# The first norm's token root moved from x to the results of the projections

**Profile.** The page is one execution under the profiler, slowest core; times in us unless marked ns, Lnnn a source line. Parts: engine busy times, 40 slices in busy tenths (PEclk is TensorE's granted clock), DMA queues, the critical chain, the costliest instruction groups (busy, mean ns, idle before and its releaser), DMA issues.

```text
span 843.3 us, 8132 instructions; the slowest of 8 cores (820.5 to 843.3 us)
## 1 busy us (share of the span) xinstructions
PE 743.2 (88%) x3212; PEld 599.2 (71%) x3212; DVE 611.8 (73%) x556; ACT 530.8 (63%) x465; POOL 1.4 (0%) x6
## 2 busy tenths in 40 slices
PE   1699889899999999998998889989999876796894
PEld 1488768688888887876867678878796564574673
DVE  4796673778787766969407986778758877887896
ACT  3554674757676768585717764656648666676772
POOL 0000000000000000000000000000000000000000
PEclk9988778788888887999999889988988999999998
DMA  8945144322858818495415784486869999999980
GB/s 213 317 116 197 56 157 161 107 75 84 275 201 266 277 44 285 160 323 186 156 51 183 266 296 169 136 263 233 290 235 338 309 338 333 346 339 340 331 316 25
DMA packets 34006, 185.38 MB, mean 220 GB/s; under 512 B 5872, under 2 KB 8304, under 8 KB 15024
## 3 DMA queue, kind: packets, MB, share of 16 engines
q1 hardware_dynamic: 33600, 184.45, 64.6%
q10 hardware_dynamic: 368, 0.41, 0.4%
HBM read 184.32 MB, written 0.52 MB: 219 GB/s over the span
## 4 chain that ended last, share of the span: by engine, by line
PE 56%; DMA 14%; DVE 14%; ACT 10%; SPq 3%; issue 3%; DVEq 0%; ACTq 0%
PE ps L1060 56%; DVE wlo L651 6%; DMA raw<-in_slab_o_mla 5%; ACT whi L360 5%; DMA raw<-in_slab_out 4%; DMA raw<-in_slab_m_lru 2%; SPq L335 2%; DMA xraw<-in_xt 2%; DVE more_lo L651 1%; DVE xc L703 1%; SPq L319 1%; DMA raw<-in_slab_m_mla 1%; ACT rr L429 1%; ACT L429 1%; ACT mult L426 1%
## 5 line engine op out<-in xcount | busy, mean ns | idle before, releaser
L651 DVE TENSOR_TENSOR wlo<-raw,whi 128x2048 fp32r<-128x2048 f32 (+2 forms) x169 | 307.9, 1853 | 69.2 <-ACT whi L360 64.8
L360 ACT ACTIVATE whi<-raw 128x2048 fp32r<-128x2048 f32 (+2 forms) x169 | 257.7, 1559 | 41.6 <-PE ps L1060 10.5
L1060 PE MATMUL ps<-h,whi 128*128 128x512 f32 (+1 forms) x672 | 231.9, 429 | 12.2 <-DVE wlo L651 9.4
L1060 PEld LDWEIGHTS ps<-h,whi 128*128 128x128 f32 (+1 forms) x672 | 140.7, 211 | 47.7 <-DVE wlo L651 11.2
L1060 PE MATMUL ps<-h,wlo 128*128 128x512 f32 (+1 forms) x336 | 143.7, 428 | 0.0
L651 DVE TENSOR_TENSOR more_lo<-more_raw,whi 128x2048 fp32r<-128x2048 f32 x36 | 81.1, 2289 | 17.3 <-ACT whi L360 17.1
L1060 PE MATMUL ps<-whi,h 128*128 128x512 f32 x272 | 86.4, 436 | 3.5 <-DVE wlo L651 3.0
L1060 PE MATMUL ps<-wlo,h 128*128 128x512 f32 x272 | 83.4, 425 | 0.0
L1060 PEld LDWEIGHTS ps<-h,wlo 128*128 128x128 f32 (+1 forms) x336 | 70.5, 210 | 16.2
L360 ACT ACTIVATE whi<-more_raw 128x2048 fp32r<-128x2048 f32 x36 | 67.8, 1909 | 22.0 <-DMA more_raw<-in_slab_o_mla 14.3
L1060 PEld LDWEIGHTS ps<-whi,h 128*128 128x128 f32 x272 | 56.2, 213 | 19.5 <-DVE wlo L651 7.7
(11 more groups left out here) (229 smaller groups left out, 975.9 us busy)
## 6 DMA issues: line engine op xcount, KB each, us to landing
raw<-in_slab_u SPq DMA_DIRECT2D x40, 512.0 KB, 6.2
raw<-in_slab_g_lru SPq DMA_DIRECT2D x16, 1024.0 KB, 6.6
raw<-in_slab_m_lru SPq DMA_DIRECT2D x16, 1024.0 KB, 7.6
raw<-in_slab_g_mla SPq DMA_DIRECT2D x16, 1024.0 KB, 6.5
raw<-in_slab_m_mla SPq DMA_DIRECT2D x16, 1024.0 KB, 7.2
more_raw<-in_slab_o_lru SPq DMA_DIRECT2D x10, 1024.0 KB, 16.4
more_raw<-in_slab_ple_gate SPq DMA_DIRECT2D x10, 1024.0 KB, 30.9
more_raw<-in_slab_o_mla SPq DMA_DIRECT2D x9, 1024.0 KB, 32.5
```

The source lines that it names most:

```text
L360: act.activation(high_of(s, 0, widths[s]), loaded(s, 0, widths[s]), ACT.Copy).then_inc(hi_ready, 1)
L651: dve.tensor_tensor(low_of(s, 0, widths[s]), loaded(s, 0, widths[s]), high_of(s, 0, widths[s]).bitcast(F32), ALU.subtract).then_inc(lo_rea ...
L1060: return pe.matmul(o, l, r, start=start, stop=stop, skip_group_check=True)
```

**Starting point.**

| what | before |
|---|---|
| median time, three runs | 838.33 us |
| profiled execution, span of the slowest core | 843.3 us |
| PE busy | 743.2 us (88%) |
| DVE busy | 611.8 us (73%) |
| ACT busy | 530.8 us (63%) |
| DMA, mean rate over the span | 220 GB/s |

**Task.**

```python
def rms_norm(x, g):
    y = x * lax.rsqrt(jnp.mean(x * x, axis=-1, keepdims=True) + EPS)
    return y * g

h = rms_norm(x, attn_norm[l])              # 512 tokens x 2048
z = h @ w_in[l]
q_lat, kv_lat, k_rope_raw, g_mla, u_lru, g_lru, m_mla, m_lru = jnp.split(z, IN_SPLITS, axis=-1)
# q_lat and kv_lat go through norms of their own; k_rope_raw is rotated;
# u_lru goes through a causal convolution over four tokens, then two block
# projections with sigmoids, then the scan; the g_ and m_ columns are gates
```

**Change tried.** x is loaded in quarters between the first slabs. `h2` holds x times the norm's weights, without the root. Squares are taken and added in the loop over slabs, and their sums over the partitions stand in TensorE's order between the first slabs. The root of each token is worked out after `q(3)` and spread over the partitions at `u(1,1)`. VectorE multiplies each pair of u features in PSUM with it ahead of the convolution (eight pairs), and the rotary key as it leaves PSUM. Own projections (`q`, the four gates) are multiplied by `rs_mine`, a root per partition, as they leave PSUM. The `kv` latents keep their missing root until their own norm, which takes it into account. `turn_z("q")` and the column sums after it stand one slab later; `angles()` moves from ahead of the loop to `q(2)`.

```diff
 @block.sync
-            sp.dma_start(con[:], consts).then_inc(consts_landed, 16)
-            sp.dma_start(vec[:], vectors).then_inc(consts_landed, 16)
-            for n in range(KD // 2):
-                sp.dma_start(xraw[:, 2 * n:2 * n + 2], xt[:, 2 * n:2 * n + 2]).then_inc(x_landed[n], 16)
+            sp.dma_start(vec[:], vectors).then_inc(vec_landed, 16)
             for s, (what, i, j) in enumerate(order):
+                if what == "u" and i == 0:
+                    for n in (2 * j, 2 * j + 1):
+                        sp.dma_start(xraw[:, 2 * n:2 * n + 2], xt[:, 2 * n:2 * n + 2]).then_inc(x_landed[n], 16)
...
 @block.scalar
+                elif name == "q" or name in GATE_JOBS:
+                    act.wait_ge(mine_ready, 1)
+                    act.activation(z[:, 0:mine], src[:, 0:mine], ACT.Identity, scale=rs_mine[:, 0:1]).then_inc(z_act, 1)
...
+                act.wait_ge(u_scaled, p + 1)
...
             def high_tokens(n):
                 for k in range(4 * n, 4 * n + 4):
-                    act.wait_ge(h_ready, k + 1)
-                    act.activation(h2[:, :, k, 0], by_tile(xraw[:, k]), ACT.Copy).then_inc(h_hi, 1)
+                    if k % 2 == 0:
+                        act.wait_ge(x_landed[k // 2], 16)
+                    act.activation(h2[:, :, k, 0], by_tile(xraw[:, k]), ACT.Identity,
+                                   scale=vec[:, V_ATTN + k:V_ATTN + k + 1]).then_inc(h_hi, 1)
...
             for s in range(N):
-                if s > 1:
-                    split(s)
+                split(s)
...
-                if what == "u" and i == 0 and j:
-                    high_tokens(j)
+                if what == "u" and i == 0:
+                    squares(j)
+                if what == "q" and j < 3:
+                    high_tokens(j + 1)
+                if key == ("q", 0, 3):
+                    root(small[:, 1, 0:4], small[:, 0, 0:4], 1)
...
+                if key == ("u", 1, 1):
+                    act.wait_ge(spread_out, 1)
+                    act.activation(rsb[:], ps[:, 6], ACT.Copy).then_inc(rs_out, 1)
...
 @block.vector
+            def scaled_features(p):
+                dve.wait_ge(slab_used, at[("u", p, 3)] + 1)
+                if p == 0:
+                    dve.wait_ge(rs_out, 1)
+                both = ps[:, 2 * (p % 2):2 * (p % 2) + 2]
+                step(dve.tensor_tensor(both, both, rsb[:].rearrange("q (a n) -> q a n", a=1).broadcast_to([P, 2, S]), ALU.mult))
+                dve.sem_inc(u_scaled, 1)
+
             def conv(p):
+                scaled_features(p)
...
+                if what == "u" and i == 0:
+                    fold(j)
+                if what == "q" and j < 3:
+                    low_tokens(j + 1)
+                if key == ("q", 0, 2):
+                    angles()
+                if key == ("q", 0, 3):
+                    dve.wait_ge(sum_done, 1)
+                    token_roots(ps[:, 7, 0:4], D, 1, diag)
+                    step(dve.tensor_copy(rs4[:], small[:, 1, 0:4]))
...
 @block.tensor
+            def token_squares(n):
+                pe.wait_ge(x_folded, n + 1)
...
+                for t in range(2):
+                    ins = token_sums(ps[:, 7], sqx[:, 2 * n % 4, t], n == 0 and t == 0, n == 3 and t == 1)
+                ins.then_inc(sum_done if n == 3 else x_summed, 1)
...
+                if what == "u" and i == 0 and j or key == ("u", 1, 0):
+                    token_squares(j - 1 if j else 3)
                 if key == ("u", 1, 1):
+                    pe.wait_ge(diag_ready, 1)
+                    mm(ps[:, 7, 8:9], con[:, C_DUP:C_DUP + P], small[:, 3, 8:9], True, True).then_inc(mine_spread, 1)
+                    spread_tokens(ps[:, 6], diag)
+                if key == ("u", 1, 2):
                     turn_z("q")
```

More of the change, by code:

```diff
@@ L56 @@
 C_TWO, C_ID, C_DUP, C_SWAP, C_FREQ = 0, T, T + P, T + 2 * P, T + 3 * P
-C_FP, C_SIGN = C_FREQ + HR, C_FREQ + HR + 1
-N_CONST = C_SIGN + 1
+C_FP, C_SIGN, C_LAST = C_FREQ + HR, C_FREQ + HR + 1, C_FREQ + HR + 2
+N_CONST = C_LAST + 1
 RAW_COLS, HI_COLS = 6 * SLAB, 4 * SLAB
@@ L181, in trunk_layer @@
         smx = sb("smx", [P, 3, 4])
-        rs_own = sb("rs_own", [P, 1])
+        rs_own, rs_mine, rs4 = sb("rs_own", [P, 1]), sb("rs_mine", [P, 1]), sb("rs4", [P, 4])
+        rsb, sqx = sb("rsb", [P, S]), sb("sqx", [P, KD // 4, 2, S])
         AT_LRU = 2 * KD * S
@@ L198, in trunk_layer @@
         [xraw] = lay(AT_LRU, ("xraw", [P, KD, S], F32))
-        sqx, fold = lay(0, ("sqx", [P, KD, S], F32), ("fold", [P, KD // 2, S], F32))
         [diag] = lay(AT_G, ("diag", [P, 4, P], F32))
@@ L232, in trunk_layer @@
         x_landed = [sem(f"x_landed{n}") for n in range(KD // 2)]
-        (hi_ready, lo_ready, slab_used, dve_step, act_step, consts_landed, late_landed, pos_landed, mask_landed, xown_landed,
-         out_stored, ones_made, x_squared, x_folded, sum_done, var_ready, root_ready, diag_ready, spread_out, h_ready, h_hi, h_lo, sp_asked, sp_exp,
+        (hi_ready, lo_ready, slab_used, dve_step, act_step, consts_landed, late_landed, pos_landed, mask_landed, vec_landed, xown_landed,
+         out_stored, ones_made, x_squared, x_folded, x_summed, mine_ready, mine_spread, rs_out, u_scaled, sum_done, var_ready, root_ready, diag_ready, spread_out, h_ready, h_hi, h_lo, sp_asked, sp_exp,
          sp_ready, p_split, angle_ready, sin_ready, xc_started, xc_free, conv_done, xc_hi, xc_lo, ri_ready,
@@ L241, in trunk_layer @@
          norm_ready, folded, gate_ready, x2_ready) = map(sem, (
-            "hi_ready lo_ready slab_used dve_step act_step consts_landed late_landed pos_landed mask_landed xown_landed "
-            "out_stored ones_made x_squared x_folded sum_done var_ready root_ready diag_ready spread_out h_ready h_hi h_lo sp_asked sp_exp "
+            "hi_ready lo_ready slab_used dve_step act_step consts_landed late_landed pos_landed mask_landed vec_landed xown_landed "
+            "out_stored ones_made x_squared x_folded x_summed mine_ready mine_spread rs_out u_scaled sum_done var_ready root_ready diag_ready spread_out h_ready h_hi h_lo sp_asked sp_exp "
             "sp_ready p_split angle_ready sin_ready xc_started xc_free conv_done xc_hi xc_lo ri_ready "
@@ L335, in _ @@
                 sp.dma_start(loaded(s, 0, widths[s]), slabs[what][i, j]).then_inc(raw_landed[s % LANDED], 16)
-                if s == 1:
+                if s == 0:
+                    sp.dma_start(con[:], consts).then_inc(consts_landed, 16)
+                if s == 3:
                     sp.dma_start(kept[:], keep).then_inc(late_landed, 16)
@@ L438, in high_tokens, with squares @@
                 for k in range(4 * n, 4 * n + 4):
-                    act.wait_ge(h_ready, k + 1)
-                    act.activation(h2[:, :, k, 0], by_tile(xraw[:, k]), ACT.Copy).then_inc(h_hi, 1)
+                    if k % 2 == 0:
+                        act.wait_ge(x_landed[k // 2], 16)
+                    act.activation(h2[:, :, k, 0], by_tile(xraw[:, k]), ACT.Identity,
+                                   scale=vec[:, V_ATTN + k:V_ATTN + k + 1]).then_inc(h_hi, 1)
+            def squares(n):
+                for c in (2 * n, 2 * n + 1):
+                    if n > 1:
+                        act.wait_ge(x_summed, n - 1)
+                    act.activation(sqx[:, c % 4], xraw[:, 2 * c:2 * c + 2], ACT.Square).then_inc(x_squared, 1)
             act.dma_start(posi[:, 0:S], pos_keys.partition_broadcast(P)).then_inc(pos_landed, 16)
@@ L446, in _ @@
             act.activation(spt[:, 1], spt[:, 0], ACT.Exp, scale=-1.0).then_inc(sp_exp, 1)
[L447 to L452, removed]
             high_tokens(0)
-            act.wait_ge(late_landed, 32)
-            act.activation(pstat[:, :, 0:T], praw[:], ACT.Copy).then_inc(p_split, 1)
             def attention_exp(h):
@@ L465, in _ @@
             for s in range(N):
-                if s > 1:
-                    split(s)
+                split(s)
                 what, i, j = order[s]
                 key = (what, i, j)
-                if what == "u" and i == 0 and j:
-                    high_tokens(j)
+                if what == "u" and i == 0:
[4 more added lines that the diff above has]
+                    root(small[:, 1, 0:4], small[:, 0, 0:4], 1)
+                if key == ("u", 1, 0):
+                    act.wait_ge(late_landed, 32)
+                    act.activation(pstat[:, :, 0:T], praw[:], ACT.Copy).then_inc(p_split, 1)
+                if key == ("u", 1, 1):
+                    act.wait_ge(spread_out, 1)
+                    act.activation(rsb[:], ps[:, 6], ACT.Copy).then_inc(rs_out, 1)
                 for p in range(PAIRS):
@@ L481, in _ @@
                         spread(p)
-                if key == ("u", 1, 0):
+                if key == ("u", 1, 1):
                     evacuate("q")
-                if key == ("u", 1, 1):
+                if key == ("u", 1, 2):
                     act.wait_ge(turned, TURNED["q"])
@@ L530, in _ @@
                     gate_of("m_lru", sm_lru)
```

(65 more changed lines are left out.)

**Outcome.** Change in run time: +2.4%.

The changed kernel took 859.96 us in the median, against 837.62 us for the kernel before beside it: a ratio of 1.0242, 95% interval 1.0151 to 1.0332. It is slower by about 20 us. These are times of the slowest core. One of the four executions of the changed kernel, 884.52 us with cores 4 to 7 at a granted clock of 0.80 to 0.82, is left out of the ratio.

The account below looks back on a forecast made before the run. TensorE was taken as nearly always busy from 36 to about 320 us. The sum 18 - 6 - 8 - 3 - 1 gave no gain to speak of, with 1 to 3 us perhaps from hidden root wait: 836 us, between 823 and 847.

Parts of the forecast that it names:

- The first matmul 18 us earlier: At the kernel's start, needing only a quarter of x and 0.5 MB of weights: first matmul near 18 us, 18 us earlier.
- Given back ahead of `u(1,0)`: Before pair 1's first slab: 6 us for sums of squares, 8 us for root, sine's table and splits; start near 66 us.
- The spread and the pass ahead of the first convolution, 3 us: Ahead of the first convolution: the root's spread, its copy and the multiplication in PSUM cost about 3 us.
- Seven further multiplications hide under a full TensorE, 1 us in all: At the later pairs: seven multiplications cost VectorE 1.2 us each but hide under a full TensorE, 1 us in all.
- That TensorE was full: From 36 to about 320 us TensorE is nearly always busy, at a granted clock near 0.81.
- The way to slower that the prediction named: VectorE, 9.3 of 10 us busy, passes added passes through the gates' matmuls: some 2 us a pair, 852 us; over 2% slower, chance 0.11.

**Why the prediction was wrong.**

The main cause of the slowdown is the multiplication of each pair's features in PSUM, put on VectorE in series ahead of the convolution, with ScalarE's first tap waiting for it. Adding that alone, as a multiplication by ones, to the kernel before made it 855.49 us instead of 835.54; taking it alone out of the changed kernel made that 835.70 us.

- **The first matmul 18 us earlier.** Right: it came at 16.4 us instead of 35.3, averaged over the cores, and the first slab was done 19.0 us earlier.
- **Given back ahead of `u(1,0)`**, the first slab of the second pair of features: 6 us for the sums of squares and 8 us for the wait for the root, the sine's table and two splits. Near in sum: 66 us were forecast for its beginning, against 70 before. The slowest core began it at 66.11 us; averaged over the cores it was 63.9 against 69.9, so the lead was 6 us and not 4. The agreement of the parts is partly luck. Between the first slab and q(3), the last slab of the query latent, the lead fell by 6 us, as forecast, but through three groups of sums of squares and a gap on TensorE that was not forecast (busy for 7.79 us of the ten from 40 us on) while VectorE worked out the rotary angles. The wait from q(3) to `u(1,0)`, forecast as 8 us, took 7.0, with the fourth group of sums in it. With the angles back ahead of the loop the kernel took 858.19 us, no measurable gain, as the same work then delays the first matmul. Not in the sum: after 5.34 us without a matmul TensorE ran `u(1,0)` at a granted clock of 0.50, its lower level, between 66 and 70 us, and needed 8.2 us for it, where 6.0 were needed before.
- **The spread and the pass ahead of the first convolution, 3 us.** Near: averaged over the cores that convolution began 2.3 us earlier than before the change, where `u(1,0)` had begun 6.0 us earlier and ended 3.9 us earlier. Not in the sum was a loss behind it: from u(1,3) to the first slab behind q's norm the lead of 1.4 us became a lag of 2.2 us. With the pass taken out, the same 3.6 us were lost there (cores 0 to 3), so it belongs to the rest of the change; that the turn of q one slab later causes it was not tested.
- **Seven further multiplications hide under a full TensorE, 1 us in all.** This is the step that failed. Each costs VectorE 1.23 us of work, as priced, and 0.99 us more of waiting for ScalarE's first tap, which had been done ahead of time before the change and had no term in the sum; the low parts of the slabs behind it came 2.2 to 2.3 us later at every pair. Over seven pairs that is about 16 us where 1 was put down. By TensorE's last matmul of a slab, averaged over the cores, the lag behind the kernel before grew from 1.7 us at u(2,1), ahead of the second convolution, to 17.8 us at u(8,3), behind the last one, and stayed near 20 us to the end.
- **That TensorE was full.** It was read from the slowest core alone, whose granted clock was 0.79 in the window from 160 to 200 us: busy for 39.81 of 40 us. Even there it was busy for only 34.1 of the 40 us from 80 to 120 us. Another core of the same execution of the kernel before, in the window from 160 to 200 us:

```profile
core 0: us, PE busy (x) PEld busy (x) DVE busy (x) ACT busy (x) POOL busy (x), PEclk, DMA share, GB/s
160.00:200.00 40.00, 37.58 (x176) 30.21 (x174) 32.32 (x42) 24.26 (x27) 0.00 (x0) 1.00 0.20 66
```

TensorE's waits on that core that ended with a low part, between 110 and 400 us, before and after (us in all, times, longest):

```profile
PE ps L1060 <- DVE wlo L651: 19.1, 14, 3.3
...
PE ps L1097 <- DVE wlo L665: 30.4, 16, 3.5
```

At the full clock TensorE had 2.4 us of gaps in that window, and its waits for VectorE's low parts were 19.1 us before and 30.4 us after. On cores 0 to 5 they were 15.4 to 20.2 us before and 27.3 to 30.6 after; on cores 6 and 7, at the lower clock, only 12.2 and 9.2 before. So TensorE already waited for VectorE on most cores, and a delay of VectorE was passed on. Whether the pass would have hidden on cores at the lower clock was not tested: core 6 ran at 0.84 between 110 and 400 us before the change and at 0.94 after it.

- **The way to slower that the prediction named** (VectorE passes every added pass on through the gates' matmuls, some 2 us a pair, 852 us) is near what happened, at 2.2 to 2.3 us a pair, though the wait for ScalarE's first tap, 0.99 us of it, is not named there; slower by over 2% got a chance of only 0.11.

**What to carry to other kernels.**

A pass of 1.2 us that is put between two engines costs its own time and the hand-over as well: count what the engine behind it did ahead of time until then, and what stands behind the pass in the same queue. Place such a pass where its input is ready and nobody waits behind it; here the same work one slab earlier took 847.67 instead of 859.96 us. Read "TensorE is full" from a core at the full clock too, since a slowly clocked core hides the waits that the others have; the shares of the chain differ in the same way (VectorE 14% on the slowly clocked core, 23 to 30% on cores 0 to 5).

**What the runs showed of the hardware.**

The cores of one execution ran the same stretch at quite different granted clocks: 0.79 on core 6 and 1.00 on core 0 between 160 and 200 us of the kernel before. TensorE's busy share differed with it (39.81 and 37.58 of 40 us).

A change of ScalarE's table cost no more than its load. The timeline of ScalarE in the kernel after:

```profile
191.02 1.34 ACT L432 ACTIVATE mult<-rr,sp 128x512 f32<-128x512 f32 x2
192.37 1.28 ACT L435 ACT_TABLE_LOAD   x1
193.67 1.33 ACT L435 ACTIVATE rr<-rr,nsp 128x512 f32<-128x512 f32 x2
```

From the end of one function (192.36) to the start of the next (193.67) it is 1.31 us. The Trainium skill, page "ScalarE: Activation LUTs", section "What ACT_TABLE_LOAD costs", gives about 1283 ns for the load, with which this trace agrees (1.28 us), and a drain of about 1380 ns on top, for 2.66 us in all; here the measured 1.31 us decides.
